# A deferred norm between two blocks, a last stage split in halves, and 416 unused bytes ahead of the x tiles

### What does this kernel compute?

```python
def rmsnorm(x, g):
    xf = x.astype(jnp.float32)
    y = xf * lax.rsqrt(jnp.mean(xf * xf, axis=-1, keepdims=True) + EPS)
    return (y * g.astype(jnp.float32)).astype(x.dtype)
...
        h = h + conv_ffn(rmsnorm(h, f_norm_g[l]), f_w_in[l], f_conv_w[l],
                         f_conv_b[l], f_w_down[l])
    return rmsnorm(h, final_norm_g)
...
    h = x
    for i in range(DEPTH):
        j = i // 2
        hn = rmsnorm_2(h, attn_norm[i])
...
        h = h + mix
        h = h + conv_glu(rmsnorm_2(h, ffn_norm[i]), ffn_w_in[i], ffn_conv_w[i], ffn_conv_b[i], ffn_w_out[i])
        e = rmsnorm_2(p[i] @ ple_w_proj[i], ple_norm[i])
        gate = jax.nn.sigmoid(rmsnorm_2(h, ple_gate_norm[i]) @ ple_w_gate[i])
        h = h + gate * e
    return rmsnorm_2(h, final_norm)
```

### Which lines change?

It has three parts.

- Between the blocks, the first norm's gain and root are no longer applied to `hT` ahead of the second norm. The second norm's gain column becomes the product of both gains, x is split early from the unnormalized `hT`, and two sums of squares are made side by side: of h, and of h times the first gain. The first gives the root `fin_rs`; the second, divided by D and times `fin_rs` squared, gives the mean of squares that the second root needs; the product of both roots scales x and the early chunks. `hT` itself gets the first norm later, among the work of the mixer. GpSimd adds no squares for these two norms; VectorE does. The filler matmuls (`keep_clock`) around the norm are removed.
- In the last stage the last gate chunk is computed as two halves in two banks, and sigmoid, product and addition are done for each half of 256 columns; VectorE makes the last squares. `hT` times the last gain is made ahead (`gained`), and after the root four multiplications of 512 columns are left, each followed by its store.
- `x_offset`, 128 x 104 float32, is allocated and not used. It moves `xB` and all that is allocated after it by 416 bytes in each partition, so that x lies 192 bytes over a split weight tile modulo 1024 (without it, 800 bytes). `raw`, `w_hi`, `w_lo`, `hT`, `vec`, `eye_ones` and `rs` stay in place.

```diff
--- before.py
+++ after.py
...
@@ -141,6 +141,7 @@
         vec = sb("vec", [P, NV])
         eye_ones = sb("eye_ones", [P, 2 * P])
         rs = sb("rs", [P, T])
+        sb("x_offset", [P, 104])
         with ExitStack() as f:
             sb("xB_early", [P, 4, 2, T], where=f)
             xB_late = sb("xB_late", [P, 4 * 2 * T], where=f)
@@ -209,6 +210,7 @@
                 gl = sb("gl", [P, 2, T], where=f)
                 pend = sb("pend", [P, RBLK, NRCH], where=f)
                 om_mu = sb("om_mu", [P, 15], where=f)
+                fin_rs = sb("fin_rs", [P, T], where=f)
                 slot = [sb(f"slot{i}", [P, RBLK, T], where=f) for i in range(12)]
         with ExitStack() as f:
             lora_w = sb("lora_w", [P, 4, 512], where=f)
...
@@ -779,13 +782,19 @@
             split_and_square("at_o", N_FF1)
             round_x(OUT_FF1, xA)
             ffn(1, N_FF1)
-            square_norm(N_FIN1)
 
             c0 = C0["hy"]
             for b in range(4):
                 square(N_HY, b)
+                for k in (2 * b, 2 * b + 1):
+                    last = nc.scalar.activation(slot[2 + k // 4][:, k % 4, :], hT[:, k, :], ACT.Square, scale=col("fin1", k))
+                last.then_inc(fin_sq, 1)
             split_hi(Chunk(c0).ahead())
-            root_norm(N_HY)
+            act.wait_ge(ss_summed, N_HY + 1)
+            inverse_root(fin_rs[:], half(4, 0), D, fin_made)
+            act.wait_ge(fin_mean, 1)
+            inverse_root(rs[:], rs[:], 1, rs_made)
+            split_hi(Chunk(c0 + 1).ahead())
             round_x(OUT_HY, xA)
 
             def log_parts(u):
...
@@ -973,9 +981,17 @@
                     c = Chunk(c0 + 1 + g)
                     if g < 3:
                         split_hi(c.ahead())
+                    elif i:
+                        square(n + 1, 2, preload=False)
+                        act.wait_ge(gate_half, 1)
+                        nc.scalar.activation(pl_sg[1][:, 0, :], half(5, 0), ACT.Sigmoid).then_inc(g_on, 1)
+                        act.wait_ge(chunk_used, c.count(1))
+                        nc.scalar.activation(pl_sg[1][:, 1, :], half(1, 0), ACT.Sigmoid).then_inc(g_on, 1)
+                        nc.scalar.preload_act_table_set("natural_log_exp_and_others")
+                        break
                     act.wait_ge(chunk_used, c.count(1))
                     if g >= 2:
-                        act.wait_ge(h_updated, 4 * (n if i == 0 else n) + g - 1)
+                        act.wait_ge(h_updated, 4 * n + g - 1)
                     nc.scalar.activation(pl_sg[g % 2][:], ps[:, GATE_BANK[g], :].rearrange("p (b t) -> p b t", b=2),
                                          ACT.Sigmoid).then_inc(g_on, 1)
                     if g == 3:
...
@@ -1279,8 +1296,21 @@
                         rest_early(n + 1, b - 1)
                 if n + 1 in EARLY:
                     rest_early(n + 1, 3)
-                if n + 1 in FOLDED:
+                if n + 1 in FOLDED and n + 1 != N_HY:
                     fold_squares(n + 1)
+                if n + 1 == N_HY:
+                    for b in (0, 4):
+                        dve.wait_ge(sq_made, 4 * N_HY + b // 2 + 2)
+                        own.mark(nc.vector.tensor_tensor(xt[:, b + 2:b + 4, :], xt[:, b + 2:b + 4, :], xt[:, b:b + 2, :],
+                                                         ALU.add))
+                    own.wait()
+                    nc.vector.tensor_tensor(xt[:, 6:8, :], xt[:, 6:8, :], xt[:, 2:4, :], ALU.add).then_inc(sq_folded, 1)
+                    dve.wait_ge(fin_sq, 4)
+                    for i in (2, 3):
+                        own.mark(nc.vector.tensor_tensor(slot[i][:, 0:2, :], slot[i][:, 0:2, :], slot[i][:, 2:4, :], ALU.add))
+                    own.wait()
+                    nc.vector.tensor_tensor(slot[2][:, 0:2, :], slot[2][:, 0:2, :], slot[3][:, 0:2, :],
+                                            ALU.add).then_inc(fin_folded, 1)
                 split_lo(Chunk(d0 + PAIRS - 1).ahead())
                 if n + 1 == N_AT:
                     split_lo(Chunk(C0["at_k"]).ahead())
@@ -1442,24 +1472,20 @@
             add_projection("at_o", N_FF1)
             root(N_FF1)
             scale_x(OUT_FF1, xA, "f_norm1")
+            link(nc.vector.tensor_tensor(col("at_norm0", 0, KD), col("fin1", 0, KD), col("at_norm0", 0, KD), ALU.mult))
             ffn(1, N_FF1)
 
-            root(N_FIN1)
-            for k in range(KD):
-                ins = nc.vector.scalar_tensor_tensor(out=hT[:, k, :], in0=hT[:, k, :], scalar=col("fin1", k), in1=rs[:],
-                                                     op0=ALU.mult, op1=ALU.mult)
-                if k % 2:
-                    ins.then_inc(h_updated, 1)
-
+            c0 = C0["hy"]
+            dve.wait_ge(fin_made, 1)
+            link(nc.vector.scalar_tensor_tensor(out=rs[:], in0=half(4, 1), scalar=1.0 / D, in1=fin_rs[:], op0=ALU.mult,
+                                                op1=ALU.mult))
+            nc.vector.tensor_tensor(rs[:], rs[:], fin_rs[:], ALU.mult).then_inc(fin_mean, 1)
+            split_lo(Chunk(c0).ahead())
             nc.vector.tensor_scalar(om_mu[:], col("rw_mu", 0, 15), -1.0, 1.0, ALU.mult, ALU.add).then_inc(mu_ready, 1)
-            dve.wait_ge(h_updated, 20)
-            for b in range(4):
-                rest_early(N_HY, b)
-            fold_squares(N_HY)
-            c0 = C0["hy"]
-            split_lo(Chunk(c0).ahead())
             root(N_HY)
+            link(nc.vector.tensor_tensor(rs[:], rs[:], fin_rs[:], ALU.mult))
             scale_x(OUT_HY, xA, "at_norm0")
+            split_lo(Chunk(c0 + 1).ahead())
 
             def diagonal(tile):
 
...
@@ -1620,6 +1645,9 @@
             with_eye(8, 2, 1)
             with_eye(10, 7, 1)
             split_lo(Chunk(c0 + 12).ahead())
+            for k in range(KD):
+                nc.vector.scalar_tensor_tensor(out=hT[:, k, :], in0=hT[:, k, :], scalar=col("fin1", k), in1=fin_rs[:],
+                                               op0=ALU.mult, op1=ALU.mult).then_inc(fin_scaled, 1)
             with_eye(14, 7, -1)
             with_eye(16, 15, 1)
             with_eye(18, 4, 1)
...
@@ -1687,6 +1717,18 @@
             scale_x(OUT_FF2, xB, "ff_norm0")
             ffn(2, N_FF2)
 
+
+            def gained(k):
+                own.mark(nc.vector.tensor_scalar(pl_sq[:, k, :], hT[:, k, :], col("fin2", k), None, ALU.mult))
+
+            def gate_tail(n):
+
+                for b in range(2):
+                    dve.wait_ge(g_on, 8 + b)
+                    link(nc.vector.tensor_tensor(pl_sg[1][:, b, :], pl_sg[1][:, b, :], pl_e[:, 6 + b, :], ALU.mult))
+                    link(nc.vector.tensor_tensor(hT[:, 6 + b, :], hT[:, 6 + b, :], pl_sg[1][:, b, :], ALU.add))
+                    nc.vector.tensor_tensor(xt[:, 6 + b, :], hT[:, 6 + b, :], hT[:, 6 + b, :], ALU.mult).then_inc(tail_sq, 1)
+                    gained(6 + b)
 
             def ple(i):
                 n, o = (N_PL0, OUT_PL0) if i == 0 else (N_PL1, OUT_PL1)
@@ -1713,12 +1755,19 @@
                     c = Chunk(c0 + 1 + g)
                     if g < 2:
                         split_lo(c.ahead())
+                    if i and g == 3:
+                        gate_tail(n)
+                        break
                     dve.wait_ge(g_on, 4 * i + g + 1)
                     link(nc.vector.tensor_tensor(pl_sg[g % 2][:], pl_sg[g % 2][:], pl_e[:, 2 * g:2 * g + 2, :], ALU.mult))
                     nc.vector.tensor_tensor(hT[:, 2 * g:2 * g + 2, :], hT[:, 2 * g:2 * g + 2, :], pl_sg[g % 2][:],
                                             ALU.add).then_inc(h_updated, 1)
                     if g == 1:
                         split_lo(Chunk(c0 + 3).ahead())
+                    if i and g:
+                        dve.wait_ge(h_updated, 4 * n + g + 1)
+                        for k in (range(4), (4, 5))[g - 1]:
+                            gained(k)
                     if n + 1 in EARLY and g:
                         rest_early(n + 1, g - 1)
                 if n + 1 in EARLY:
@@ -1836,10 +1885,11 @@
             ffn(3, N_FF3)
             ple(1)
 
+            own.wait()
             root(N_FIN2)
-            for k in range(KD):
-                nc.vector.scalar_tensor_tensor(out=xt[:, k, :], in0=hT[:, k, :], scalar=col("fin2", k), in1=rs[:],
-                                               op0=ALU.mult, op1=ALU.mult).then_inc(xt_made, 1)
+            for b in range(4):
+                nc.vector.tensor_tensor(xt[:, 2 * b:2 * b + 2, :], pl_sq[:, 2 * b:2 * b + 2, :],
+                                        rs[:].unsqueeze(1).broadcast_to([P, 2, T]), ALU.mult).then_inc(xt_made, 1)
 
 
         @block.tensor
@@ -1869,23 +1919,21 @@
                 for _ in range(n):
                     plain(ps[:, bank, 0:P], ones, ones)
 
-            def sum_quarters(n, quarters, idle=True):
+            def square_sums(n, quarters):
 
                 for b in quarters:
-                    if b == 1:
```

(69 more changed lines are left out.)

### What did one profiled run look like?

How to read it: one execution, slowest core, us unless ns; L and a number is a source line. 1 busy time by engine, 2 the same in 40 slices (tenths; PEclk the granted TensorE clock), 3 DMA queues, 4 the chain that set the end, 5 groups by cost and what they waited for, 6 DMA issues and landing times.

```text
span 1321.5 us, 29315 instructions
## 1 busy us (share of the span) xinstructions
PE 1300.0 (98%) x12222; PEld 1268.0 (96%) x12222; DVE 913.0 (69%) x1297; ACT 758.1 (57%) x977; POOL 44.1 (3%) x37
## 2 busy tenths in 40 slices
PE   9999999999999999999999999999999999999997
PEld 8999999998899999999989899999999889999997
DVE  4789886488479876468746387666578779666556
ACT  6667665367657665357554166554476876554444
POOL 1010000010010000010000010000001001000000
PEclk9999999999999999999999999999999999999999
DMA  8455555545345555535401135555435335555520
GB/s 333 175 208 191 191 190 191 191 191 195 125 160 191 191 190 191 191 122 191 160 34 37 65 136 211 182 184 199 179 141 187 130 128 200 192 190 190 191 96 33
DMA packets 31981, 220.63 MB, mean 167 GB/s; under 512 B 3712, under 2 KB 3840, under 8 KB 6160
## 3 DMA queue, kind: packets, MB, share of 16 engines
q1 hardware_dynamic: 30672, 213.36, 44.7%
q0 software_dynamic: 784, 4.85, 1.1%
q10 hardware_dynamic: 432, 1.05, 0.2%
HBM read 218.20 MB, written 1.05 MB: 166 GB/s over the span
## 4 chain that ended last, share of the span: by engine, by line
PE 87%; DVE 8%; ACT 3%; issue 1%; DMA 1%; POOL 0%; SPq 0%; DVEq 0%; ACTq 0%; POOLq 0%
PE ps L1850 22%; PE ps L1851 21%; PE ps L1852 21%; PE ps L1861 17%; DVE w_lo L1102 2%; PE ps L1856 2%; PE ps L1857 2%; PE ps L1858 2%; ACT w_hi L503 1%; DVE xt L1154 1%; PE ps L2072 1%; DMA raw<-stream 1%; DVE xA L1164 1%; DVE xB L1164 0%; DVE xB L1126 0%
## 5 line engine op out<-in xcount | busy, mean ns | idle before, releaser
L1102 DVE TENSOR_TENSOR w_lo<-raw,w_hi 128x2048 fp32r<-128x2048 f32 x197 | 449.9, 2288 | 149.3 <-ACT w_hi L503 148.8
L503 ACT ACTIVATE w_hi<-raw 128x2048 fp32r<-128x2048 f32 x197 | 376.2, 1913 | 169.8 <-PE ps L1852 165.4
L1850 PE MATMUL ps<-xB,w_hi 128*128 128x256 f32 x1120 | 314.4, 281 | 1.7 <-DVE up_acc L1228 1.7
L1852 PE MATMUL ps<-xB,w_lo 128*128 128x256 f32 x1120 | 312.7, 279 | 0.0
L1851 PE MATMUL ps<-xB,w_hi 128*128 128x256 f32 x1120 | 312.6, 279 | 0.0
L1850 PEld LDWEIGHTS ps<-xB,w_hi 128*128 128x128 f32 x1120 | 210.5, 188 | 3.1 <-DVE up_acc L1228 1.9
L1850 PE MATMUL ps<-xA,w_hi 128*128 128x256 f32 x744 | 210.7, 283 | 0.5 <-DVE w_lo L1102 0.5
L1851 PEld LDWEIGHTS ps<-xB,w_hi 128*128 128x128 f32 x1120 | 210.5, 188 | 0.1
L1852 PEld LDWEIGHTS ps<-xB,w_lo 128*128 128x128 f32 x1120 | 210.5, 188 | 0.0
L1851 PE MATMUL ps<-xA,w_hi 128*128 128x256 f32 x744 | 207.7, 279 | 0.0
L1852 PE MATMUL ps<-xA,w_lo 128*128 128x256 f32 x744 | 207.6, 279 | 0.0
(11 more groups left out here) (295 smaller groups left out, 1909.3 us busy)
## 6 DMA issues: line engine op xcount, KB each, us to landing
raw<-stream SPq DMA_DIRECT2D x199, 1024.0 KB, 4.8
raw<-stream SPq DMA_DIRECT2D x4, 512.0 KB, 7.6
at_bias<-rel POOLq DMA_DIRECT2D x1, 2048.0 KB, 8.1
hT<-x_t SPq DMA_DIRECT2D x4, 256.0 KB, 7.0
lora_w<-lora POOLq DMA_DIRECT2D x1, 1024.0 KB, 5.1
out_t<-xt SPq DMA_DIRECT2D x4, 256.0 KB, 2.4
hcon<-hyc POOLq DMA_DIRECT2D x1, 576.0 KB, 4.0
wsT<-wst ACTq DMA_DIRECT2D x1, 512.0 KB, 4.4
```

Of the source, the lines that this page charges most:

```text
L503: nc.scalar.activation(w_hi[c.slot][:], raw[c.slot][:], ACT.Copy).then_inc(hi_made, 1)
L1102: nc.vector.tensor_tensor(w_lo[c.slot][:], raw[c.slot][:], w_hi[c.slot][:].bitcast(F32), ALU.subtract).then_inc(lo_made, 1)
L1850: nc.tensor.matmul(out, wh, xh, start=start, stop=False, skip_group_check=True)
L1852: return nc.tensor.matmul(out, wl, xh, start=False, stop=stop, skip_group_check=True)
```

### What were the times without the change?

| what | value |
|---|---|
| median of three runs | 1323.11 us |
| the profiled execution's own time | 1323.27 us |
| its span | 1321.5 us |
| granted TensorE clock, mean | 0.997 of full speed |
| PE busy | 1300.0 us, 98% |
| DVE, ACT, POOL busy | 913.0, 758.1, 44.1 us |
| DMA, mean | 167 GB/s |
| share of the chain that ended last | PE 87%, DVE 8%, ACT 3%, issue 1%, DMA 1% |
| fp32r matmuls with 256 columns of x in xA, xB or hid, lines 1850 to 1852 | 3 x (1120 + 744 + 704) = 7704 |
| the same at line 1861 | 480 + 352 + 240 + 176 = 1248 |
| matmuls with w_hi or w_lo moving, 256 columns, lines 1856 to 1858 | 3 x (96 + 64) = 480 |

### What was predicted before the run?

TensorE was taken to bound the kernel almost everywhere; 5 us between the blocks and 1.5 to 2 at the end made about 7, to 1316, and no more than 3 from the unused bytes gave 1313 us, range 1270 to 1319.

### Faster or slower?

New time over old: 0.9968, so close to no change.

The changed kernel takes 1318.24 us (median of six runs, 1316.5 to 1324.89) against 1323.13 us (six runs, 1321.9 to 1325.28). The ratio is 0.9968, 95% interval 0.9955 to 0.9982: faster by 0.3%, where 0.8% was forecast. The two medians lie 4.9 us apart; the interval of the ratio leaves room for 2.4 to 6.0 us. The profiled execution is the slowest of the six, 1324.89 us with a span of 1323.1 us, so its length alone says nothing for the change; what it shows stage by stage does.

A forecast was written before the change was run, and what follows sets the result against it.

The forecast's parts named there:

- the deferred norm: Between the blocks: the 9.3 us hole before the next stage's first product shrinks to 3 to 4 us; 5 us saved.
- the last stage: From sigmoid to the span's end, 11.6 us: half-width work, fewer sums and shorter final scaling save 1.5 to 2 us.
- the 416 unused bytes: Streamed matmuls: moving x against the weights may change their spacing; likeliest gain no more than 3 us.
- a chance of up to 45: Some 8,950 streamed matmuls gain up to 5 ns each, 45 us, near 1272; notable gain about one chance in three.
- mostly covered: Between the blocks: the double root chain ends behind some 8 us of early matmuls; VectorE's added folds may cost 1 us.
- The other side: Streamed matmuls: each of 8,950 costs 2 ns more at x's new place, 18 us, ending near 1334; slower 0.08.

### Why was the prediction wrong in its size?

Forecast were 1313 us, 10 us less than before, from three terms: 5 us for the deferred norm, 1.5 to 2 us for the last stage, and some 3 us as the likely worth of the 416 unused bytes, with a chance of up to 45. Measured is 4.9 us less (1318.24 for 1323.13 us). Two terms were too large: the two structures brought 4.3 us where 7 were counted, and the bytes about 1 us where 3 were counted.

**The main cause of the measured outcome is the two structures.** Without the unused bytes the same kernel took 1319.36 us against 1323.62, 4.3 us less (ratio 0.9972, interval 0.9961 to 0.9983). With them it took 1318.24 and 1318.0 us on two occasions; the intervals of all three ratios overlap, so the bytes' worth on top is about 1 us and not told from nothing. The two structures were not run apart; how the gain divides between them is read from one trace, that of the kernel without the bytes, where it is 4.2 us between the blocks and 1.4 us in the last stage. Their sum, 5.6 us, is more than the 4.3 us of the medians and within the 5 us by which that kernel's runs differ.

**The deferred norm: 5 us forecast and 4.2 measured in that trace, but by luck: the gain and what was lost of it again were both put far too small.** The prediction let the hole of 9.3 us between the last product of one block and the first of the next shrink to 3 or 4. It closed entirely, because early x of the first channels is made while the last products of the stage before still run:

```profile
567.08 0.91 ACT L516 ACTIVATE xB<-hT,vec 128x256 fp32r<-128x256 f32 x2
```

stands ahead of the last `hid` matmuls in that trace, and TensorE is 11.6 us ahead at its best: 9.0 for the hole, 1.1 for a second wait that the kernel before has in its early products, and 1.5 because in the kernel before the clock fell to 1.2 GHz behind the hole. The prediction then called the longer chain to the second root "mostly covered", with 1 us back. This is the step that failed. Of the lead of 11.6 us, 7.4 are lost again:

- 1.7 us where TensorE waits for the second sum of squares and makes it;
- 1.5 us where a PSUM bank is not yet read out;
- 2.4 us in a wait ahead of the low-rank products of the mixer;
- 1.8 us right behind that wait, where those products run at 1.2 GHz for 3.4 us. In a second trace of the changed kernel the clock did not fall there, and the wait alone, 2.45 us, was lost.

So the fall of the clock in the main moved from one place to the other, 1.5 us for 1.8. The prediction had no term for it on either side. With the second sum left out (a kernel whose output is no longer the reference's), the first loss was gone and the second was 0.7 us, while the wait ahead of the low-rank products stayed, 2.24 us idle for 2.25. There ScalarE is the limit: in the ten microseconds around it, it is 97% busy, TensorE 72%:

```profile
core 0: us, PE busy (x) PEld busy (x) DVE busy (x) ACT busy (x) POOL busy (x), PEclk, DMA share, GB/s
595.00:605.00 10.00, 7.23 (x51) 6.35 (x52) 7.26 (x15) 9.66 (x12) 0.00 (x0) 1.00 0.61 225
```

It splits weights, loads a table and reads the banks, and what TensorE did early only lengthened its own wait for that. That ScalarE's order or load there would give it back was not tried.

**The last stage: forecast 1.5 to 2 us, measured 1.4.** From the last product to the end it takes 9.6 us for 11.9, and the sum matmuls moved ahead cost 0.9. The final scaling of 3.25 us takes 2.50.

**The unused bytes: the mechanism that the prediction could not decide is there, its size for this place was wrong.** The place of x against the weights does set the spacing of the streamed matmuls. The likely 3 us had no row behind them, and the estimate of the most that could be gained took the spacing of the filler matmuls, 112 ns, as the mark. At the chosen place the matmuls run at 113.3 or at 117.8 ns, each stretch at one of them, where before nearly all ran at 116.7. The longest stretches were mostly at the slow level: in three traces with the 416 bytes the mean spacing was 117.06, 116.36 and 116.40 ns against 116.81, which on 9552 matmuls is 2.4 us more, 4.3 less and 3.9 less. Alone in the kernel before, the bytes gave 1321.26 us for 1323.62 (0.9986, interval 0.9972 to 1.0001).

**The other side** was a loss of 2 ns on each matmul at a bad place, 18 us. It did not happen with 416 bytes; with 224 it did and was larger: 3.3 ns on each, and 26 us in all (1349.99 for 1324.17 us). That is less than 9552 times 3.3 ns, 31.5 us; where the rest went was not traced.

The Trainium skill, "TensorE: Matmul & The Clock Gate", section "Step-by-step: what each phase is for", gives the distance between matmuls in a stream as their columns at 2.4 GHz and about 2.5 ns, which it measured at 128 and 512 columns. An estimate by it for 256 columns is 109 ns. No streamed fp32r stretch here is that short: the measured ones are 113.3 to 120.0 ns, so for this kernel the measurement decides.

### What carries over to other kernels?

An early start of one engine is worth only the distance to the next limit: before counting a closed hole as gained, look for the next place where that engine needs another one, and see how busy that one is there. Look at the granted clock behind both waits as well: here the old one cost 1.5 us that way and the new one 1.8. When a layout moves a streamed operand, read the spacing of the matmuls from the trace, because a nanosecond on 9552 of them is 10 us, more than both structures brought. And where executions of one kernel lie 8 us apart, take several traces before a level is called the kernel's own.

### What did the runs show of the hardware?

- In four placements of x, the spacing of fp32r matmuls of 128x128 weights on 256 columns of x, both in SBUF, went with the start of x against the start of the weight blocks (512 bytes each) modulo 512: 116.7 ns in nearly all groups at 288 bytes (the kernel before, and again after a move by 512 bytes: ratio 1.0002, interval 0.9993 to 1.0012), 113.3 or 117.8 at 192, and 120.0 at 0, which made the whole kernel 2.0% slower. Why the place matters is shown by no run.
- The Trainium skill, "SBUF — State Buffer", section "SBUF: two separate sides", states that TensorE never waits on other engines' accesses. The traces agree: between 100 and 265 us in the kernel before, the spacing is 116.66 ns while VectorE is busy and 116.62 while it is idle. What differs between the placements is where TensorE's own two operands lie.
- At 192 bytes two spacings exist for the same instructions. A stretch keeps the one that it starts with: in one execution 1415 matmuls ran at 117.8 ns, in another at 113.3, which is 6.4 us. At 288 bytes too a short stretch can run at another level: 211 matmuls at 117.8 ns at 66 us in the kernel before, and 227 at 362 us in the changed kernel without the bytes, each at 116.7 in the other trace.
- The granted clock fell from 2.4 to 1.2 GHz for 3.4 us at a time, at places that differ between the executions: at 580 us in the kernel before, behind idle times of TensorE of 1.3 and 0.7 us, and at 605 us in the changed kernel, as TensorE's wait of 2.2 us ended (the window with its PEclk of 0.62), where four of the low-rank products took 3.51 us:

```profile
604.00:608.00 4.00, 2.72 (x4) 1.20 (x5) 3.71 (x7) 3.69 (x5) 0.00 (x0) 0.62 0.60 250
```

  In its second trace, at the full clock and behind the same wait, the same four took 1.95:

```profile
605.96 1.95 PE L1911 MATMUL ps<-lora_w,w_wlal 128*128 128x512 f32 x4 [2.20 <-DVE slot L1525]
```

  The first execution also had a single pause of 2.03 us in its chain, at 712 us, that no wait explains. Such things, and the levels, are among what the two traces differ by; that they make up the whole spread of the runs is not shown.
